# Memory squares and position columns moved to the first values' evacuation, and two steps of a fourth output product started earlier

## The edit

`memory_act` and the eight copies of the position columns (now `positions`) hang on the second value evacuation instead of on the first query, and `memory_dve` on the last value evacuation. Each window copy is left alone in `shifts`. At the end of `Weave` TensorE does two k steps of a fourth output product, ahead of the last k steps of the first three; `begun` now holds the steps begun of each product.

```diff
--- before.py
+++ after.py
@@ -490,7 +490,7 @@
         class Products:
 
 
-            def __init__(self, jobs, upto=None, abreast=(), begun=0, made=0, begin=None):
+            def __init__(self, jobs, upto=None, abreast=(), begun=(), made=0, begin=None):
                 self.dense, self.upto, self.abreast = Jobs(jobs, range(6)), upto, abreast
                 self.begun, self.made, self.begin = begun, made, begin or {}
 
@@ -506,9 +506,9 @@
                 self.dense.issue(sp, self.upto)
 
             def tensor(self, pe):
-                for n in range(self.begun):
-                    self.dense.product(pe, n, KD)
-                for n in range(max(self.begun, self.made), len(self.dense.jobs)):
+                for n, steps in enumerate(self.begun):
+                    self.dense.product(pe, n, steps)
+                for n in range(max(len(self.begun), self.made), len(self.dense.jobs)):
                     if n not in self.abreast:
                         self.dense.product(pe, n)
                     elif n == self.abreast[0]:
@@ -910,16 +910,22 @@
 
         def shifts(i):
             def hook(act, done):
-                act.wait_ge(cst_loaded, 48)
                 act.wait_ge(rotated, 1)
                 for odd in range(2):
                     to_ = slice(odd * 64, (odd + 1) * 64)
                     for g in range(2):
                         src = proj[g * 64:(g + 1) * 64, (NKC, NVC)[i], :].rearrange("p (n r) -> p r n", r=16)
                         act.activation(xs[to_, i, :, g, 0:32], src[:, odd:16:2, :], ACT.Copy).then_inc(cmp_x, 1)
-                        pe_ = par("pe_k" if i == 0 else "pe_v")[to_].rearrange("p (h r) -> p r h", h=2)
+            return hook
+
+        def positions(act, done):
+            act.wait_ge(cst_loaded, 48)
+            for i in range(2):
+                for odd in range(2):
+                    to_ = slice(odd * 64, (odd + 1) * 64)
+                    pe_ = par("pe_k" if i == 0 else "pe_v")[to_].rearrange("p (h r) -> p r h", h=2)
+                    for g in range(2):
                         act.activation(xs[to_, i, :, g, 32:34], pe_[:, odd:16:2, :], ACT.Copy).then_inc(cmp_x, 1)
-            return hook
 
         def windows(pe, step):
             if step == 0:
@@ -993,9 +999,9 @@
         jobs.append(xfac.row_job(xdiag, 0, cols))
         for t in range(1, TT):
             values_gates(t)
-        jobs[-3]["act_then"] = swap_then(0)
+        jobs[-3]["act_then"] = all_of(swap_then(0), positions, memory_act)
         jobs[-1]["act_then"] = turn_act
-        jobs[-1]["dve_then"] = all_of(gates_bias, together_then(0))
+        jobs[-1]["dve_then"] = all_of(gates_bias, together_then(0), memory_dve)
 
         def query(i, **hooks):
             n = fm(EVEN["nq"], i * P, NQ + i, 0.125)
@@ -1003,8 +1009,8 @@
             return n
 
         q = query(0)
-        jobs[q].update(act_then=all_of(shifts(0), shifts(1), swap_then(1), swap_then(2), swap_then(3), memory_act),
-                       dve_then=all_of(together_then(1), together_then(2), memory_dve))
+        jobs[q].update(act_then=all_of(shifts(0), shifts(1), swap_then(1), swap_then(2), swap_then(3)),
+                       dve_then=all_of(together_then(1), together_then(2)))
         query(1, act_then=swap_then(4), dve_then=together_then(3))
         query(2, between=windows, act_then=all_of(halves, swap_then(5)), dve_then=together_then(4))
         mcols = len(jobs)
@@ -1221,6 +1227,8 @@
                                                        pTc[:, t, e, :], start=False, stop=False, skip_group_check=True)
                                 mm.then_inc(a_group, 1)
 
+                out0.dense.product(pe, 3, 0, 2)
+
             @staticmethod
             def vector(dve):
                 def step(ins):
@@ -1423,7 +1431,7 @@
         row1 = fac1.rows[0]
         for i in range(2):
             fm1(ODD[12], i * P, times(eq[i], row1, 0.125), "dve")
-        out0 = Products(jobs, upto=ODD[12] + 2, begun=3, begin=dict(act=turns["act"], dve=turns["dve"]))
+        out0 = Products(jobs, upto=ODD[12] + 2, begun=(KD, KD, KD, 2), begin=dict(act=turns["act"], dve=turns["dve"]))
 
 
         jobs = []
```

## The program it belongs to

```python
def nsa_compress(a, pe, w1, w2):
    idx = np.arange(n_cmp)[:, None] * NSA_CMP_STRIDE + np.arange(NSA_CMP_LEN)[None, :]
    blocks = a[:, idx] + pe[None, None, :, None, :].astype(a.dtype)
    hid = jax.nn.silu(jnp.einsum('bnlgd,lde->bnge', blocks, w1))
    return jnp.einsum('bnge,ef->bngf', hid, w2)

def even_layer(...):
    h = rms_norm(x, norm_g)
    (nq, nkc, nvc, nks, nvs, nkw, nvw, ng, nz, mq, mk, mv, mz, eq, ez) = _split(h @ w_in, EVEN_SPLITS)
    kc = nsa_compress(rot(nkc), pe_k, w1_k, w2_k)
    vc = nsa_compress(heads(nvc), pe_v, w1_v, w2_v)
    ...
    m_out = memory_attention(heads(eq), mem_n, w_mem_kv)       # mem_n = rms_norm(mem, mem_norm_g)
    y = jnp.concatenate([a_out * jax.nn.silu(nz), b_out * jax.nn.silu(mz),
                         m_out * jax.nn.silu(ez)], axis=-1) @ w_out
    return x + y
```

## Where the time went without the edit

| what | value |
|---|---|
| median of three runs | 2203.89 us (2203.37 to 2205.07) |
| profiled execution: time, span | 2202.85 us, 2201.1 us |
| TensorE matmuls busy | 2162.5 us (98%) |
| VectorE busy | 658.9 us (30%) |
| ScalarE busy | 543.6 us (25%) |
| chain that ended last, TensorE's share | 95% |
| mean granted TensorE clock | 0.996 |

### Profiler output for the unedited kernel

The page is one execution under the profiler, slowest core; times in us unless marked ns, Lnnn a source line. Parts: engine busy times, 40 slices in busy tenths (PEclk is TensorE's granted clock), DMA queues, the critical chain, the costliest instruction groups (busy, mean ns, idle before and its releaser), DMA issues.

```text
span 2201.1 us, 19807 instructions
## 1 busy us (share of the span) xinstructions
PE 2162.5 (98%) x8056; PEld 1058.8 (48%) x8056; DVE 658.9 (30%) x1113; ACT 543.6 (25%) x1069; POOL 0.2 (0%) x4
## 2 busy tenths in 40 slices
PE   9999999999999999999999999999999999999998
PEld 5445565544444555444444555554444433333346
DVE  3455544323211322412342443332140010100036
ACT  3745343220000231311122434221031100000024
POOL 0000000000000000000000000000000000000000
PEclk9999999999999999999999999999999999999999
DMA  8311212132222111133221121132538999999961
GB/s 205 73 39 39 74 42 60 51 100 77 77 77 86 39 50 58 44 86 84 82 73 42 42 74 39 38 86 78 226 137 336 410 398 405 409 409 409 409 252 39
DMA packets 162266, 316.55 MB, mean 144 GB/s; under 512 B 41280, under 2 KB 73152, under 8 KB 162176
## 3 DMA queue, kind: packets, MB, share of 16 engines
q1 hardware_dynamic: 159824, 313.29, 39.6%
q10 hardware_dynamic: 2352, 2.00, 0.3%
HBM read 312.83 MB, written 2.10 MB: 143 GB/s over the span
## 4 chain that ended last, share of the span: by engine, by line
PE 95%; ACT 2%; DMA 2%; DVE 1%; issue 0%; SPq 0%; DVEq 0%
PE bank L444 61%; PE bank L2528 10%; PE bank L2575 5%; PE bank L2442 2%; PE bank L2464 2%; PE bank L1159 2%; PE bank L1209 2%; PE bank L1181 2%; PE bank L1493 2%; PE bank L2116 1%; PE bank L1486 1%; PE bank L2106 1%; DMA wide<-in_w_exp_up 1%; PE bank L2160 1%; DMA ring<-in_w_exp_gate 1%; PE bank L2456 1%
## 5 line engine op out<-in xcount | busy, mean ns | idle before, releaser
L444 PE MATMUL bank<-hT,ring 128*128 128x512 f32 (+1 forms) x1632 | 732.6, 600 | 5.2 <-DMA ring<-in_l_w_in 5.2
L444 PEld LDWEIGHTS bank<-hT,ring 128*128 128x128 f32 (+1 forms) x1632 | 302.9, 191 | 359.4 <-issue 350.9
L444 PE MATMUL bank<-ring,hT 128*128 128x512 f32 (+2 forms) x576 | 218.4, 538 | 0.0
L444 PEld LDWEIGHTS bank<-ring,hT 128*128 128x128 f32 x576 | 103.5, 190 | 107.8 <-issue 105.1
L2528 PE MATMUL bank<-wide,xg 128*64 128x512 f32 x488 | 124.8, 595 | 2.6 <-DMA wide<-in_w_exp_up 1.2
L444 PE MATMUL bank<-rz,ring 128*128 128x512 f32 x256 | 111.3, 592 | 0.0
L2528 PE MATMUL bank<-ring,xg 128*64 128x512 f32 x352 | 100.2, 595 | 1.5 <-DMA ring<-in_w_exp_gate 1.5
L2575 PE MATMUL bank<-wide,hidT 128*64 128x512 f32 x304 | 78.3, 595 | 2.9 <-ACT hidT L2647 2.9
L444 PEld LDWEIGHTS bank<-rz,ring 128*128 128x128 f32 x256 | 48.6, 190 | 61.2 <-issue 61.0
L2528 PEld LDWEIGHTS bank<-wide,xg 128*64 128x64 f32 x488 | 38.7, 137 | 77.0 <-issue 77.0
L1316 ACT ACTIVATE att_pt<-bank 128x1024 f32<-128x1024 f32 (+1 forms) x37 | 35.3, 954 | 155.7 <-PE bank L1181 155.7
(11 more groups left out here) (434 smaller groups left out, 2308.7 us busy)
## 6 DMA issues: line engine op xcount, KB each, us to landing
wide<-in_w_exp_down SPq DMA_DIRECT2D x76, 512.0 KB, 13.0
ring<-in_l_w_in SPq DMA_DIRECT2D x18, 2048.0 KB, 7.8
wide<-in_w_exp_gate SPq DMA_DIRECT2D x68, 512.0 KB, 9.4
wide<-in_w_exp_up SPq DMA_DIRECT2D x54, 512.0 KB, 12.2
ring<-in_w_exp_up SPq DMA_DIRECT2D x50, 512.0 KB, 9.6
ring<-in_w_exp_down SPq DMA_DIRECT2D x42, 512.0 KB, 14.1
ring<-in_w_in SPq DMA_DIRECT2D x10, 2048.0 KB, 8.0
ring<-in_w_exp_gate SPq DMA_DIRECT2D x38, 512.0 KB, 10.2
```

Of the source, the lines that this page charges most:

```text
L444: mm = pe.matmul(self.out(n), *mats[i], start=i == 0, stop=i == len(mats) - 1)
```

## Timing with the edit

The edit hardly moved the run time (-0.32%).

The median went from 2204.47 us (2203.37 to 2205.07) to 2196.87 us (2194.35 to 2199.68), six runs each: a ratio of 0.9968 with a 95% interval of 0.9957 to 0.9979, that is about 7 us less (between 4.6 and 9.5). The profiled execution after took 2194.35 us.

The account below looks back on a forecast made before the run. The kernel was taken as bound by TensorE, busy 98% of the span, so only its waits and clock give time. Terms -3.8 - 2.7 + 0.9 - 0.9 = -6.5 us gave 2197.6 us, range 2195.5 to 2201.5.

Parts of the forecast that it names:

- The wait: TensorE's wait before the memory's sums of squares (L622), ended by ScalarE's last memory square and its addition, goes: -3.8 us.
- The clock: Granted clock of 0.50 from inside that wait until about 86 us slows products and sums; removing it: -2.7 us.
- The new wait: TensorE waits about 0.9 us before the window products, as window copies start 3.4 us later and are 1.9 us shorter.
- The last gating: Before the first output product's last k steps (L1288), two extra steps, about 1.7 us, fill the 0.9 us wait.
- The sum: Over the whole kernel, -3.8 - 2.7 + 0.9 - 0.9 = -6.5 us, giving 2197.6 us.
- The way to the other side: Clock falls at window products' wait, later wait returns: 2.7 us lost, expert stage keeps rest, 2204.5 us; chance slower 0.03.

## Looking back

### Why the prediction was right, and where its sizes were off

The main cause: TensorE no longer stands idle 3.85 us before the memory's column sums, and no longer runs at half clock behind that idle time. With the memory's work alone moved forward the kernel took 2196.86 us, as with the whole change (2196.87 us), against 2204 us before. In the terms below, the opening stretch is the time on TensorE from the start of the first query's product to the start of the sum of the halves behind the fourth query: 38.41 us in the trace before, 32.70 us after.

At the end of the wait, in the trace before (VectorE's last addition of squares, and the evacuation that stands behind the squares on ScalarE):

```profile
80.20 0.42 DVE L682 TENSOR_TENSOR mem_acc<-mem_acc,mem_sq 128x256 f32<-128x256 f32 x1 [0.28 <-ACT mem_sq L675]
```

```profile
80.07 0.57 ACT L574 ACTIVATE proj<-bank 128x512 f32<-128x512 f32 x1
```

- **The wait.** The forecast was that the wait before the memory's column sums goes away whole, 3.8 us less. In the trace before, the memory's last square ended on ScalarE at 80.16 us, its addition on VectorE at 80.62 us, and the column sums began at 80.77 us; after, they follow the window products without a gap. The profile puts the wait down to an evacuation on ScalarE that ends at 80.64 us, right behind the squares. The times can't separate the two, but the kernel's code does: the column sums wait for the finished additions and for a bank that the second value evacuation had freed, not for that evacuation. So the reading that the memory's last square and its addition end the wait held. The squares stood in ScalarE's program behind eight window copies, eight position copies and twelve swap copies, and the first memory copy started at 74.42 us, as the last swap copy ended, though the memory's data had landed at about 27.2 us (issued at 15.6 us, 11.6 us on the way). The Trainium skill, "PSUM — Partial Sum Buffer", section "Engine vs sequencer instructions", says that the queues of ScalarE and VectorE are strictly first in, first out; the start at 74.42 us, 47 us after the data had landed, agrees.
- **The clock.** The forecast was that the half clock behind that wait goes too, another 2.7 us less. With the memory's work left as late as before and the wait filled by four matmuls whose results nothing reads, the opening stretch took 35.61 us, 2.8 us less than in the trace before, and the 16 records of the fourth query took 7.11 us instead of 9.50. So the loss goes with TensorE's idleness, and it is a term of its own. Its size isn't fixed: in another execution of the same opening code the half clock lasted about 3.4 instead of 6.9 us and the stretch took 37.31 us, which leaves 1.7 us for the clock. The 2.7 us fit the one trace that they were read from. The Trainium skill, "TensorE: Matmul & The Clock Gate", section "What's actually happening", says that "the default state is throttled, and activity releases the throttle"; the filled wait agrees.
- **The new wait.** The forecast was 0.9 us of new waiting before the window products, because the work put ahead of the sines delays the window copies; measured 0.88 us. That the figure fits so closely is partly luck: two terms behind it were off and cancelled. The eight position copies take 1.40 us back to back (0.175 us each), not the 1.9 us taken from rows in which each stood between two larger copies, so the sines came 3.3 us later instead of about 4 (56.90 against 54.79 us, in an execution that was 1.2 us ahead there), and the window copies began 2.6 us later instead of 3.4 (61.63 against 60.20 us). And the window copies became only 1.1 us shorter (5.28 against 6.36 us), not 1.9. The position copies' move thus gained nothing here: with the memory's work moved alone the opening stretch was even 0.2 us shorter than with both (32.49 against 32.70 us). Only where the memory's work stayed behind did moving the position copies shorten it, by 0.9 us (37.48 us).
- **The last gating.** The forecast was 0.9 us less, as two k steps of about 1.7 us, done anyway later, are put into the 0.9 us in which TensorE waited for the last gating. Measured 0.93 us with the whole change (1.96 us to 1.03 us between two starts) and 0.94 us with the steps alone.
- **The sum.** The forecast was 6.5 us less and 2197.6 us; from the median of 2203.89 us known then the sum gives 2197.4 us, and no term is named for the other 0.2 us. The opening stretch and the one at the last gating are 5.7 and 0.9 us shorter, together 6.6 us; the medians differ by 7.6 us, within the interval of 4.6 to 9.5 us. Part of that may be half clock elsewhere: the profiled execution before had a mean granted clock of 0.996, while 14 of 27 further runs of that kernel had 0.994, and no trace of those was kept. The rest of the difference of the two profiled executions, 1.9 us, shows in parts that the change doesn't touch: 1.2 us in the first products, which in a kernel with the old opening code were through even earlier (at 33.94 us, against 35.79 and 34.58), and the remainder in the expert stage, where one clock fall less gave 1.7 us and about 1 us was given back, 0.7 us of it in longer waits for weights. Up to that fall nothing had been given back: the two traces stand 7.86 us apart there, the 6.6 and the 1.2.
- **The way to the other side.** A slower kernel was thought possible if the clock fell at the new wait before the window products as well and a later wait came back. At 0.88 us, and at 0.7 us with the memory's work alone, the clock stayed at 1.00, and the wait before the column sums did not come back.

### What to carry to other kernels

Where TensorE is busy 98% of the span, read its granted clock behind each of the few waits: here waits of 2.0 to 3.85 us cost another 1.7 to about 3 us when the clock fell with them. Find the in-order queue in which the awaited work stands, and move it to where that engine idles and its data has already landed, counting what is delayed by it against the slack of its next user. Where a wait can't be removed, filling it with matmuls that nobody reads can still pay, here 1.7 to 2.8 us in the opening stretch of one trace; and what takes 0.9 us is judged in the trace between two fixed points, since whole times of one kernel spread over more than that.

### What the runs showed of the hardware

- Length alone didn't decide whether the clock fell. Behind waits of 3.85 us (two executions) and 2.69 us (one) it fell to 0.50; behind 0.35, 0.7 and 0.88 us it stayed at 1.00. The expert stage has two waits of 2.0 us, each followed by 16 records of the same kind. In the six traces of this study these records took 3.69 us six times and 5.38 us six times, with the fallen clock beside the one and 1.00 beside the other: the same wait in the same code did or didn't cost 1.7 us more. That is a source of the spread between executions of one kernel, and the clock and the time of whole runs go together: of 27 runs of the kernel before, the three with a mean granted clock of 0.997 took 2198.99 to 2199.41 us, and the 14 with 0.994 took 2204.03 to 2207.25 us.
- A shorter wait didn't mean a shorter time at half clock: behind 3.85 us the mean clock over 77 to 87 us gives about 6.9 us at half, behind 2.69 us also 6.9 us, and in another execution behind 3.85 us only 3.4 us (each worked out as twice the missing share times the length of the stretches).
- The clock also fell with no wait shortly ahead: with the memory's work alone moved, as TensorE did the 64 records of 32 columns for the compressed scores (from 98.99 us; the clock fell near 102 us), while TensorE counted as busy all through. With the two early k steps alone it fell at about 107 us, just behind the same 64 records. In the trace after, the same records and what follows ran at 1.00. With the memory's work alone moved:

```profile
102.00:104.00 2.00, 2.00 (x14) 0.54 0.00 0
104.00:106.00 2.00, 2.00 (x4) 0.61 0.00 0
```
